# First modulation weights in chunks, context Fourier sums as they land, latent half moved behind the context tiles

### Which function is being tuned?

```python
def modulation(cond, w, b):                      # w: 1024 x 6144 per layer
    return jnp.split(jax.nn.silu(cond) @ w + b, 6, axis=-1)
def modulate(x, shift, scale):
    return x * (1.0 + scale[:, None, :]) + shift[:, None, :]

# layer 0, for the context (p) and the latent (s) tokens
hp = modulate(xp, sh1_p, sc1_p)
hs = modulate(xs, sh1_s, sc1_s)
proj = h @ w_in                                  # 1024 -> 512 (f) + 512 (q) + 128 (k) + 128 (v)
f, q, k, v = jnp.split(proj, [512, 1024, 1152], axis=-1)
q = rms_norm_head(q); k = rms_norm_head(k)       # the latent q, k also get axial rope
out = concat([fourier_mix(f), attention(q, k, v)]) @ w_out
# fourier_mix: real part of fft2 over (tokens, 64 channels of a group)
xp = layer_norm(alpha * xp + gate_p * out, g, b) # then the conv FFN, then layer 1
```

### What was edited?

The first shift and scale (16 chunks of 128 columns) get a weight layout of their own, `w_first`: 8 pieces of 512 KB in SBUF, piece k holding shift k and scale k. As each lands, TensorE forms the two, VectorE adds the bias and modulates context chunk k, and TensorE adds that chunk into the Fourier sums of seven token tiles kept in PSUM banks 0 to 6; bank 7 holds the modulation and then takes the eighth tile. The latent residual is requested only once context chunk 5 is modulated; its modulation runs between the context's head norms, and its Fourier sums stand, with the context's channel DFT, between the context and the latent q/k/v tiles. The remaining 32 chunks of 128 columns of layer 0 come in 11 `ada` pieces instead of 10, of which the context tiles take three. `GP` moves from the latent residual's room to that of the latent Fourier sums.

```diff
-    order = [(("ada", 0, s), ("ada", 0, s)) for s in range(6)]
-    order += [(("f", k), ("f", 1, 7)) for k in range(2)]
+    order = [(("in", 0), ("in", 0)), (("f", 0), ("f", 1, 7))]
+    order += [(("in", k), ("in", k)) for k in range(1, 4)] + [(("f", 1), ("f", 1, 7))]
+    order += [(("in", k), ("in", k)) for k in range(4, 8)]
     order += [(("qkv", k), ("qkv", 1, 7)) for k in range(2)]
-    order += [(("ada", 0, s), ("ada", 0, s)) for s in range(6, 16)]
+    order += [(("ada", 0, s), ("ada", 0, s)) for s in range(11)]
...
-ADA_AT = {2: 6, 4: 7, 6: 8}
-ADA_AT.update({8 + i: 9 + i for i in range(7)})
+ADA_AT = {2: 0, 4: 1, 6: 2}
+ADA_AT.update({8 + i: 3 + i for i in range(8)})
...
+        def f_mm(h, i, k, b):
+            pe.wait_ge("w", "f", k // 4)
+            pe.wait_ge("md", h, k)
+            w = wslot("f", k // 4)[:, 512 * (k % 4):512 * (k % 4) + 512]
+            return mm(bank(b), hh[h][:, k, i * 128:(i + 1) * 128], w, start=k == 0, stop=k == 7)
+
+        def f_prompt():
+            for k in range(8):
+                w = wslot("in", k)[:, 0:2048].rearrange("p (k n) -> p k n", n=256)
+                claim([7], ("dv_in", k))
+                pe.wait_ge("w", "in", k)
+                pe.wait_ge("scT")
+                for jj in range(2):
+                    for kk in range(8):
+                        ins = mm(bank(7)[:, 4 * k + 2 * jj:4 * k + 2 * jj + 2], w[:, kk, jj * 128:(jj + 1) * 128],
+                                 scT[:, 2 * kk:2 * kk + 2], start=jj == 0 and kk == 0, stop=kk == 7,
+                                 skip_group_check=True)
+                ins.then_inc(*C.inc("pe_done", "in", k))
+                for i in range(7):
+                    if k == 0:
+                        claim([i], ("fS", 0, i))
+                    ins = f_mm(0, i, k, i)
...
+            claim([7], ("fS", 0, 7))
+            for k in range(8):
+                ins = f_mm(0, 7, k, 7)
...
+        def f_sample(i):
+            claim([i % 4], ("fS", 1, i))
+            for k in range(8):
+                ins = f_mm(1, i, k, i % 4)
...
         def qkv_pass():
-            for g in range(16):
-                h, i = divmod(g, 8)
-                qkv_tile(h, i, ADA_AT.get(g))
-                if h == 0:
-                    dft_prompt(i)
-                else:
-                    dft_sample(i)
-                    dft_channels(0, i // 2, i % 2, 7)
-                if g > 1:
-                    transposes((g - 2) // 8, (g - 2) % 8)
+            for i in range(8):
+                qkv_tile(0, i, ADA_AT.get(i))
+                dft_prompt(i)
+                if i > 1:
+                    transposes(0, i - 2)
+            for c in range(4):
+                dft_channels(0, c, 0, 6)
+                dft_channels(0, c, 1, 7)
+                f_sample(2 * c)
+                f_sample(2 * c + 1)
+                if c < 2:
+                    transposes(0, 6 + c)
+            for i in range(8):
+                qkv_tile(1, i, ADA_AT.get(8 + i))
+                dft_sample(i)
+                if i > 1:
+                    transposes(1, i - 2)
...
-        for s in range(6):
-            claim([s % 4], ("modraw", 0, s))
-            ada_mms(0, s, bank(s % 4)[:, 0:6], True)
-        f_pass(0)
-        f_pass(1)
+        f_prompt()
         qkv_pass()
...
     (ScalarE, before latent tile 0)
+                    root(0, 7)
+                    for c in range(4):
+                        fold_prompt(c, 0)
+                        fold_prompt(c, 1)
+                        act.wait_ge("bd", 0, c, 1)
+                        f_tile(1, 2 * c)
+                        f_tile(1, 2 * c + 1)
...
     (VectorE)
+        def modulate_prompt():
+            for k in range(8):
+                dve.wait_ge("in", k)
...
+                tt(m4[:, :, k, :], bank(7)[:, 4 * k:4 * k + 4].rearrange("p (a c) -> p a c", c=2),
+                   b3[:, :, k:k + 1].broadcast_to([128, 2, 2]), ALU.add).then_inc(*C.inc("dve_done", "modin", k))
+                dve.wait_ge("modin", k)
+                ts(dv[:, 0, :, A1S, k], m4[:, 1, k, :], 1.0, None, ALU.add, ALU.bypass).then_inc(
+                    *C.inc("dve_done", "dv_in", k))
+                modulate(0, k)
...
+            for i in range(8):
+                mean_square(0, i)
+                if i > 1:
+                    move_transposed(0, i - 2)
+                if i > 0:
+                    heads(i - 1)
+                modulate(1, i)
...
     (SyncE)
+        sp.e.dma_start(out=cbf[:, :], in_=cbf_in).then_inc(*C.inc("cbf_in", "cbf"))
+        sp.e.dma_start(out=dftp, in_=dftp_in).then_inc(*C.inc("dftp_in", "dftp"))
+        sp.wait_ge("md", 0, 5)
         for c in range(8):
             load_x(1, c, "x", 1, c)
```

More of the change, by code:

```diff
@@ L94, in drain @@
             pass
-MOD_ACT = (2, 4, 7)
 ENGINES = ["pe_done", "act_done", "dve_done", "pool_done"]
@@ L150, in place_loads, with ada_chunks @@
     return slot, before
-ADA_AT = {2: 6, 4: 7, 6: 8}
-ADA_AT.update({8 + i: 9 + i for i in range(7)})
+ADA_AT = {2: 0, 4: 1, 6: 2}
+ADA_AT.update({8 + i: 3 + i for i in range(8)})
+def ada_chunks(l, s):
+    j0 = 16 + 3 * s if l == 0 else 3 * s
+    return j0, min(3, 48 - j0)
 NORMS = [(0, 0, "mix", 0), (0, 1, "mix", 0), (0, 0, "ffn", 0), (0, 1, "ffn", 0), (1, 0, "mix", 0), (1, 1, "mix", 0),
@@ L196, in emit @@
     dfts_in = din("dfts", [128, 8, 512], BF16)
-    w_ada = din("w_ada", [2, 16, 128, 3072])
+    w_first = din("w_first", [8, 128, 2048])
+    w_ada = din("w_ada", [27, 128, 3072])
     w_f = din("w_f", [2, 128, 2048])
@@ L243, in emit @@
     GS = fS0.rearrange("p (c s n) -> p c s n", s=2, n=512)
+    GP = fS[1].rearrange("p (c s a) (q n) -> p c s a q n", s=2, a=1, n=128)
     qT = [carve(ACTR, 4096).rearrange("p (j t) -> p j t", t=T)]
@@ L257, in emit @@
     pT = [pT0[:, i * 1024:(i + 1) * 1024] for i in range(4)]
-    GP = pT0.rearrange("p (c s q n) -> p c s q n", s=2, q=4, n=128)
     assert o <= 2 * 8 * T
@@ L348, in ada_mms @@
             pe.wait_ge("w", "ada", l, s)
-            pe.wait_ge("scT")
-            for jj in range(3):
+            for jj in range(ada_chunks(l, s)[1]):
                 for k in range(8):
@@ L354, in ada_mms @@
             ins.then_inc(*C.inc("pe_done", "ada", l, s))
[L356 to L365, removed]
+        def f_mm(h, i, k, b):
[19 more added lines that the diff above has]
+                    ins = f_mm(0, i, k, i)
+                    if k == 7:
+                        ins.then_inc(*C.inc("pe_done", "f", 0, i))
+            claim([7], ("fS", 0, 7))
+            for k in range(8):
+                ins = f_mm(0, 7, k, 7)
+            ins.then_inc(*C.inc("pe_done", "f", 0, 7))
+        def f_sample(i):
+            claim([i % 4], ("fS", 1, i))
+            for k in range(8):
+                ins = f_mm(1, i, k, i % 4)
+            ins.then_inc(*C.inc("pe_done", "f", 1, i))
         def transposes(h, i):
@@ L424, in dft_channels @@
                 out = bank(b).rearrange("p (q n) -> p q n", n=128)
-                gc, gs = GP[:, c, 0], GP[:, c, 1]
+                gc, gs = GP[:, c, 0, 0], GP[:, c, 1, 0]
                 edge = gs[:, :, 0:1] if mirror else gc[:, :, 0:1]
@@ L670, in activate, with f_tile @@
             return act.e.activation(out=out, in_=in_, func=func, scale=scale, bias=bias)
[L672 to L675, removed]
+        def f_tile(h, i):
+            act.wait_ge("f", h, i)
+            activate(fS[h][:, i, :], bank(i % 4 if h else i), AF.Copy).then_inc(*C.inc("act_done", "fS", h, i))
         def root(h, i):
@@ L699, in qkv_tile @@
             activate(sq32, qk, AF.Square).then_inc(*C.inc("act_done", "sq", h, i))
-            if g > 0:
-                root((g - 1) // 8, (g - 1) % 8)
+            if i > 0:
+                root(h, i - 1)
             if h == 0:
@@ L706, in qkv_tile @@
             if g in ADA_AT:
-                s = ADA_AT[g]
-                activate(mod[:, 0, 6 * s:6 * s + 6], bank(2 * p + 1)[:, 256:262], AF.Copy)
+                j0, nj = ada_chunks(0, ADA_AT[g])
+                activate(mod[:, 0, 2 * j0:2 * j0 + 2 * nj], bank(2 * p + 1)[:, 256:256 + 2 * nj], AF.Copy)
             activate(va[h][:, i, :, 0:64], v.rearrange("p (k d) -> p k d", d=64), AF.Copy).then_inc(
@@ L715, in fold_prompt @@
             out = hh[0][:, c, :].rearrange("p (q n) -> p q n", n=256)
-            src = bank(7).rearrange("p (q n) -> p q n", n=128)
+            src = bank(6 + mirror).rearrange("p (q n) -> p q n", n=128)
             if mirror:
@@ L726, in qkv_pass @@
                 h, i = divmod(g, 8)
-                if g == 0:
-                    for c in range(8):
-                        act.wait_ge("md", 1, c)
+                if g == 8:
+                    root(0, 7)
[5 more added lines that the diff above has]
+                        f_tile(1, 2 * c + 1)
                 qkv_tile(g)
@@ L733, in qkv_pass @@
                     sq, c0 = i // 2, 2 * (i % 2)
-                    activate(GP[:, c0:c0 + 2, :, sq, :],
```

(71 more changed lines are left out.)

### What does the profiler show before the change?

How to read it: one execution, slowest core, us unless ns; L and a number is a source line. 1 busy time by engine, 2 the same in 40 slices (tenths; PEclk the granted TensorE clock), 3 DMA queues, 4 the chain that set the end, 5 groups by cost and what they waited for, 6 DMA issues and landing times.

```text
span 1634.5 us, 22108 instructions; the slowest of 8 cores (1630.0 to 1634.5 us)
## 1 busy us (share of the span) xinstructions
PE 1483.0 (91%) x8368; PEld 696.0 (43%) x8368; DVE 947.7 (58%) x996; ACT 715.0 (44%) x795; POOL 360.6 (22%) x325
## 2 busy tenths in 40 slices
PE   0488897889999998999999989998999999999994
PEld 0245444454444443444444434443444444444442
DVE  0237843536777244999512772773999513999425
ACT  0234457994444433555413334334555414444334
POOL 1014600002444000344300000000344300444300
PEclk9989998899999999999999999999999999999997
DMA  9975625756444432444544333433444533556682
GB/s 183 227 149 90 116 41 98 124 97 159 75 77 82 85 65 39 76 74 75 102 74 70 69 63 64 72 52 52 78 75 75 100 61 52 111 111 123 110 149 92
DMA packets 39767, 150.79 MB, mean 92 GB/s; under 512 B 5360, under 2 KB 7920, under 8 KB 39408
## 3 DMA queue, kind: packets, MB, share of 16 engines
q0 software_dynamic: 29584, 124.14, 45.1%
q1 hardware_dynamic: 10080, 25.24, 4.8%
HBM read 264.05 MB, written 9.44 MB: 167 GB/s over the span
## 4 chain that ended last, share of the span: by engine, by line
PE 78%; DVE 7%; ACT 6%; issue 3%; DMA 3%; SPq 2%; POOL 0%; DVEq 0%; ACTq 0%; POOLq 0%
PE psall L343 78%; ACT x L670 3%; DMA x<-xT 3%; SPq L1387 2%; ACT convr L670 2%; DVE convr L910 2%; DVE x L910 1%; DVE convr L1019 1%; ACT rstd L670 1%; DVE convr L919 1%; DVE convr L913 0%; DVE rstd L913 0%; DVE actr L910 0%; DVE rstd L916 0%; PE psall L581 0%
## 5 line engine op out<-in xcount | busy, mean ns | idle before, releaser
L343 PE MATMUL psall<-h,slot 128*128 128x512 bf16 x3840 | 835.7, 380 | 6.9 <-ACT h L670 4.7
L343 PEld LDWEIGHTS psall<-h,slot 128*128 128x128 bf16 x3840 | 375.6, 98 | 462.5 <-issue 12.4
L913 DVE SCALAR_TENSOR_TENSOR convr<-psall,vec,convr 128x1023 f32<-128x1023 f32 (+1 forms) x352 | 447.7, 1279 | 75.4 <-ACT convr L670 56.2
L343 PE MATMUL psall<-actr,slot 128*128 128x512 bf16 x1664 | 371.2, 381 | 6.3 <-POOL actr L1313 3.3
L670 ACT ACTIVATE convr<-psall,vec 128x1024 f32<-128x1024 f32 x176 | 195.9, 1113 | 302.5 <-POOL actr L1313 175.8
L913 DVE SCALAR_TENSOR_TENSOR x<-psall,dv,x 128x1024 f32<-128x1024 f32 (+1 forms) x72 | 83.7, 1165 | 328.8 <-PE psall L343 328.8
L670 ACT ACTIVATE convr<-x 128x1024 bf16<-128x1024 f32 (+1 forms) x144 | 130.3, 953 | 303.9 <-DVE x L913 303.9
L343 PEld LDWEIGHTS psall<-actr,slot 128*128 128x128 bf16 x1664 | 163.5, 98 | 206.4 <-issue 13.0
L1313 POOL TENSOR_TENSOR actr<-convr 128x1024 bf16<-128x1024 f32 x88 | 208.4, 2368 | 9.0 <-ACT convr L670 5.4
L910 DVE TENSOR_TENSOR x<-x,rstd 128x1024 f32<-128x1024 f32 (+1 forms) x144 | 156.7, 1098 | 1.8
L1304 POOL DMA_DIRECT2D slot<-w_up x88 | 50.3, 572 | 486.3 <-PE psall L343 461.6
(11 more groups left out here) (73 smaller groups left out, 609.0 us busy)
## 6 DMA issues: line engine op xcount, KB each, us to landing
slot<-w_up POOLq DMA_DIRECT2D x88, 512.0 KB, 5.1
slot<-w_down POOLq DMA_DIRECT2D x40, 704.0 KB, 6.4
slot<-w_ada POOLq DMA_DIRECT2D x32, 768.0 KB, 9.4
x<-xT SPq DMA_DIRECT2D x24, 512.0 KB, 30.9
slot<-w_conv POOLq DMA_DIRECT2D x16, 768.0 KB, 6.8
slot<-w_out POOLq DMA_DIRECT2D x16, 512.0 KB, 5.2
yT<-x SPq DMA_DIRECT2D x8, 512.0 KB, 2.6
yT<-x SPq DMA_DIRECT2D x16, 256.0 KB, 2.1
```

Source lines behind the costliest of these rows:

```text
L343: return pe.e.matmul(*a, **k)
L913: return dve.e.scalar_tensor_tensor(out=out, in0=in0, scalar=scalar, in1=in1, op0=op0, op1=op1)
```

### How long did it take before?

| | before |
|---|---|
| time, median of 3 runs | 1637.05 us (1635.68 to 1715.92) |
| profiled execution | 1636.09 us, span 1634.5 us |
| PE busy | 1483.0 us (91%) |
| DVE busy | 947.7 us (58%) |
| ACT busy | 715.0 us (44%) |
| POOL busy | 360.6 us (22%) |
| chain that ended last | PE 78%, DVE 7%, ACT 6%, DMA 3%, SPq 2% |
| DMA busy, first four of 40 slices | 9, 9, 7, 5 tenths (PE: 0, 4, 8, 8) |

### What happened to the run time?

Change in run time: +0.26%.

The changed kernel takes 1642.24 us (median) against 1637.13 us for the kernel before in the same comparison; the ratio is 1.0026, 95% interval 1.0016 to 1.0035. That is 4 to 5 us slower, where 17 us faster was forecast, and outside the range of 1608 to 1630.

What follows compares the result with a forecast made beforehand. Where the change acts, the prediction took the kernel to be bound by its loads. First tile 34 us earlier, less 19 given back, plus 2 hidden: 17 us saved, 1620 us, 8 times in 10 between 1608 and 1630.

Steps and rivals of the forecast that it cites:

- The stage is bound by its loads, and the first projection tile ends near 70 us: Start of the kernel, where TensorE idles for loads: the first projection tile ends near 70 us instead of 104.4, 34 earlier.
- The context tiles step every 5.6 us: Context tiles: a ScalarE and VectorE loop sets the 5.6 us step; VectorE's added 0.8 us per tile fits under 1.4.
- One free slot, 3 us late per tile: Context tiles, strongest way to slower: modulation pieces load behind the previous one's use; 3 us per tile costs 24, giving 1644.
- The latent sums alone give back 19 us, of which 2 hide: Between the tile groups: 64 Fourier matmuls cost 15 us, 24 channel matmuls about 4; two or three hide behind context tiles.
- Nothing later changes its work: After the early part of the chain: all 17 us saved come early, and later work stays the same.

Runs made afterwards that it cites:

- run 34: Not a run label: the words come from "the tiles need while they run 34 us earlier", where "run" is a verb and 34 us a time.

### Why was the prediction wrong?

**The main cause.** All times of tiles here are those at which ScalarE begins to drain a tile's q and k, averaged over the eight cores. The first tile comes 33.9 us earlier, as forecast (34), and nearly all of it is spent again inside the q/k/v tiles: 13.1 us between the first and the last context tile on waits for a store and for modulation pieces, 20.3 us between the context and the latent tiles, 3.7 us at the second latent tile. With -33.9 and -1.0 (latent tiles two to eight) this gives +2.2, the last latent tile's drain against the kernel before; the kernel ends 4 to 5 us later. The sum of the forecast had 17 us for the middle one of these and nothing for the others. The largest term it left out is the waits in the context tiles: with five store buffers and without the three context pieces' loads the kernel took 1628.28 us instead of 1642.24, and the context tiles 37.0 us instead of 50.7. That run, 8 us above the forecast of 1620, pays what the rest of this section names: 3 us at the seam, 4 at the second latent tile, 2 behind the tiles.

**"The stage is bound by its loads, and the first projection tile ends near 70 us": right.** It ended at 69.45, and on the mean of the cores the first tile is drained 33.9 us earlier (34 forecast). The chunks do not bring it by themselves: with the latent half put back in its old place the first tile is drained at 98.7 us and the time is 1635.35, the kernel before within its interval. The move without the chunks was not run.

**"The context tiles step every 5.6 us": the step that failed.** From the first to the last of them they took 50.7 us instead of 37.6, a step of 7.2 us. The loop of ScalarE and VectorE was read as the only thing that holds these tiles, and VectorE's added modulation was checked against it; rightly, since without the waits, and with that modulation in them, the tiles took 37.0 us. What the sum put at nothing is the wait for transfers that the tiles need while they run 34 us earlier, with the DMA still full until 94 us. There are two. The first tile's values are stored behind the latent residual and 2.5 MB of rope and DFT data on the same queue: issued at 71.1 us, landed at 94.3, and ScalarE stood 13.8 us for the buffer. The page "DMA: Bandwidth & Descriptors" of the Trainium skill says, under "Queues, rings and completion order", that SyncE's transfers share one ring on each DMA engine and that its descriptors are taken in ring order; the trace agrees, as the DFT data ahead landed at 94.0 and the store 0.3 us after. And the modulation piece of tile 4 (768 KB), requested at 78.1 us, 2.1 us after the one free weight slot came back, took 14.4 us. In the kernel before the tiles began when the bulk loads were in. Its first store still took 11.1 us beside two modulation pieces, but ScalarE stood only 2.2 us for it; and those pieces were requested together, 17 us before the first was used, because the Fourier weights had left their slots. Mending one wait uncovers the other: five store buffers alone gave 6 us, no context pieces alone 8, both 14.

**"One free slot, 3 us late per tile": half right.** It was named as the way to slower, at 3 us for each of eight tiles, 24 us and 1644 in all. That 1644 lies near the measured 1642 is luck. It was not 3 us at each tile: with the store wait taken away TensorE stood 7.8 us for the piece of tile 4, while the residual streamed, and in the changed kernel tile 6 came 2 us late. Without these loads 7.0 us came back in the context tiles. The store, whose removal alone gave 5.2 us, was not seen. GpSimd issued both loads 2 to 5 us after the slot was free, behind its own head work; what issuing them at once would give was not tried.

**"The latent sums alone give back 19 us, of which 2 hide": right in kind, mis-sized by 3.** The stretch from the last context tile to the first latent one (the seam) grew by 20.3 us instead of 17. In the run without the two waits, where it is as long, the 64 matmuls took 16.6 us (15 forecast), the first 16 of them 5.7 us instead of 3.6 at a low granted clock, and the 24 channel matmuls 4.8 (4 forecast, without a row for it). Nothing hid: TensorE waited 1.7 us for ScalarE at the seam, and the first latent tile's own 3.4 us, which used to run ahead under the loop, came on top. These four make up, within half a microsecond, the 26 us of the stretch, where the kernel before has its usual step of 5.7. Taking out 56 of the 64 matmuls gave back 8.3 us of the stretch: of 13.4 us less in the sums, 2.7 went to a wait for the last modulated latent chunk, and about 2.3 to TensorE's other work there, which ran slower.

**"Nothing later changes its work": true of the work, wrong by about 5 us of waiting.** The Fourier weights now hold two slots until the latent tiles begin, so the second latent tile's piece can be requested only then, and the step to that tile is 10.8 us instead of 7.1. Not loading it, with the two waits of the context tiles gone too, shortened the step from 11.0 to 4.9 us. A further 1.6 us are lost between the last latent tile (+2.2) and the first FFN product (+3.8), and about as much in the other runs with the chunked start (last tile 11.6 us earlier and FFN 9.2 without the two waits; 3.8 and 1.3 with the latent half in its old place). No run was made on it, and its cause is open; the eleventh modulation piece, taken by the last latent tile, is common to these runs.

### What carries over to other kernels?

When a change starts a stage earlier, list every transfer that the stage itself issues or needs, small stores with few buffers above all, and read from the trace whether the DMA is still full at the new time: a store of 64 KB behind queued loads took as long as the loads here (23.2 us), and 11 us beside two weight loads on the other queue. Count the free slots at the new time as well: weights held longer by a moved pass turn later loads from ahead of use into behind use, and a load that is issued behind other work of its engine starts later than its slot is free. A block of TensorE work that is moved to stand between two interleaved passes costs more than its matmuls: here also the work of the next tile that used to run ahead (3.4 us), a wait at the seam (1.7 us) and some matmuls at a low granted clock (2 us).

### What did the runs show of the hardware?

The same 64 KB store took 23.2 us from issue to landing behind the queued loads and 1.7 to 1.9 us once they were through (the stores issued at 100 and 112 us). What stands before it on its own queue is not all: in the kernel before, with nothing before it there, the first store took 11.1 us and the second 8.0, while modulation pieces came in on GpSimd's queue.

With less TensorE work the rest of it ran slower. Windows of the run without the two waits (five store buffers, context pieces not loaded) and of the same run with 56 of the 64 latent Fourier matmuls left out (columns: window, its us, busy us of PE, PEld, DVE, ACT and POOL, granted clock, DMA share, GB/s):

```profile
107.00:113.00 6.00, 4.27 (x19) 1.66 (x18) 4.79 (x9) 3.91 (x12) 1.38 (x1) 0.58 0.11 30
113.00:117.00 4.00, 4.00 (x21) 1.84 (x20) 2.91 (x7) 1.20 (x2) 2.24 (x3) 0.78 0.06 18
117.00:130.00 13.00, 13.00 (x78) 6.24 (x77) 0.86 (x4) 6.33 (x14) 2.70 (x4) 1.00 0.31 32
```

```profile
111.00:120.00 9.00, 8.61 (x53) 4.17 (x54) 3.72 (x9) 6.12 (x15) 4.95 (x6) 0.66 0.47 51
```

TensorE stood still for parts of the seam and was granted 0.58 of its clock, near the lower of its levels (1.2 of 2.4 GHz); with all matmuls it worked on and was back at 1.00 from 117 us, with the short sums it was still at a mean of 0.66 from 111 to 120. The chunked start pays the same: from 40 to 60 us of the changed kernel, with pauses for each chunk, the granted clock is 0.59 (1.00 in the kernel before, where TensorE did little then). Whether it costs anything is open. TensorE then still waits 1.6 us for the projection weights at 67.55; but their load was requested at 54.52, right after the seventh chunk's modulation matmuls, and these stood behind seven sums that took 3.04 us.
